# Where x, the turned attention output and the big scratch begin relative to the weight slots

**Trace summary.** One profiled execution on the slowest core, in us unless ns is written; L12 is line 12 of the kernel. 1 busy time (PEld: TensorE's weight loads), 2 busy tenths in 40 slices (PEclk: granted clock), 3 DMA queues, 4 the chain that ended last, 5 costly groups with the idle time before them and its releaser, 6 DMA issues. The chain is left out here.

```text
span 2345.6 us, 32826 instructions
## 1 busy us (share of the span) xinstructions
PE 2246.2 (96%) x14070; PEld 1930.2 (82%) x14070; DVE 1482.8 (63%) x1880; ACT 1019.0 (43%) x1236; POOL 0.2 (0%) x4
## 2 busy tenths in 40 slices
PE   6998989999998999999999999999999999999997
PEld 3765667777786878999889877999988988789997
DVE  4777543333346567655778767675678777767576
ACT  4255442112225346434574445443556534445354
POOL 0000000000000000000000000000000000000000
PEclk9999989999998999999999999999999999999999
DMA  8540034444423252455655554455555555455552
GB/s 329 198 162 1 19 143 173 176 162 189 162 101 115 90 144 73 163 197 199 222 191 206 189 183 144 180 196 186 196 196 193 194 184 202 147 177 184 189 191 106
DMA packets 61704, 389.97 MB, mean 166 GB/s; under 512 B 6640, under 2 KB 11128, under 8 KB 16376
## 3 DMA queue, kind: packets, MB, share of 16 engines
q1 hardware_dynamic: 61560, 387.88, 45.6%
HBM read 386.79 MB, written 1.06 MB: 165 GB/s over the span
## 5 line engine op out<-in xcount | busy, mean ns | idle before, releaser
L1688 DVE TENSOR_TENSOR w_lo<-raw,w_hi 128x2048 fp32r<-128x2048 f32 x300 | 683.1, 2290 | 483.2 <-ACT w_hi L1222 481.2
L1222 ACT ACTIVATE w_hi<-raw 128x2048 fp32r<-128x2048 f32 x300 | 571.7, 1914 | 686.3 <-PE PS L516 348.0
L514 PE MATMUL PS<-x_hi_lo,w_hi 128*128 128x256 f32 (+1 forms) x2112 | 638.3, 302 | 16.6 <-DVE w_lo L1688 8.1
L515 PE MATMUL PS<-x_hi_lo,w_lo 128*128 128x256 f32 (+1 forms) x2112 | 634.6, 300 | 0.0
L516 PE MATMUL PS<-x_hi_lo,w_hi 128*128 128x256 f32 (+1 forms) x2048 | 609.3, 298 | 0.0
L514 PEld LDWEIGHTS PS<-x_hi_lo,w_hi 128*128 128x128 f32 x2112 | 399.2, 189 | 45.2 <-issue 23.9
L515 PEld LDWEIGHTS PS<-x_hi_lo,w_lo 128*128 128x128 f32 x2112 | 399.9, 189 | 16.4
L516 PEld LDWEIGHTS PS<-x_hi_lo,w_hi 128*128 128x128 f32 x2048 | 386.9, 189 | 14.2
L514 PE MATMUL PS<-w_hi,x_hi_lo 128*128 128x512 f32 (+1 forms) x800 | 319.7, 400 | 22.4 <-DVE w_lo L1688 11.5
L516 PE MATMUL PS<-w_lo,x_hi_lo 128*128 128x512 f32 (+1 forms) x800 | 315.1, 394 | 0.0
L515 PE MATMUL PS<-w_hi,x_hi_lo 128*128 128x512 f32 (+1 forms) x800 | 314.8, 393 | 0.0
(11 more groups left out here) (308 smaller groups left out, 2131.1 us busy)
## 6 DMA issues: line engine op xcount, KB each, us to landing
raw<-chunks_in SPq DMA_DIRECT2D x348, 1024.0 KB, 4.8
bias_ring<-brows_in SPq DMA_DIRECT2D x32, 256.0 KB, 5.0
G<-nrows_in SPq DMA_DIRECT2D x2, 1536.0 KB, 6.7
BIG<-rel_in SPq DMA_DIRECT2D x4, 512.0 KB, 7.6
free_b<-rel_in SPq DMA_DIRECT2D x4, 512.0 KB, 7.9
tabt<-tabs_in SPq DMA_DIRECT2D x1, 1280.0 KB, 10.5
X<-x_in SPq DMA_DIRECT2D x1, 1024.0 KB, 8.7
X<-ctx_in SPq DMA_DIRECT2D x1, 1024.0 KB, 10.8
```

Source lines behind the costliest of these rows:

```text
L514: pe.matmul(o, lhs[0], rhs[0], start=start, stop=False, **more)
L515: pe.matmul(o, lhs[1], rhs[0], start=False, stop=False, **more)
L1222: act.activation(w_hi[:, i % HI_RING, :], ring[:, n % RING, :], ACT.Copy).then_inc(*hi_ready.now(n))
L1688: dve.tensor_tensor(w_lo[:, c % RING, :], ring[:, c % RING, :], w_hi[:, i % HI_RING, :].bitcast(F32), ALU.subtract).then_inc(*lo_ready.now(c))
```

**Starting point.**

- median of 3 runs: 2352.18 us (2349.44 to 2352.38)
- span of the profiled execution: 2345.6 us
- TensorE matmul busy: 2246.2 us, 96%, 14070 instructions
- TensorE weight load busy: 1930.2 us, 82%
- VectorE busy: 1482.8 us, 63%
- ScalarE busy: 1019.0 us, 43%
- DMA, mean: 166 GB/s

**Computes.**

```python
# first block, each of 2 layers
x = x + g_a * (y_x @ w_out[l])
x = x + g_f * swiglu(modulate(rms_norm(x, norm_ffn_g[l]), sh_f, sc_f), ffn_w_in[l], ffn_w_out[l])
...
# second block, each of 2 layers
z = h @ w_in[i] + b_in[i]
...
merged = jax.nn.sigmoid(gm) * (y_m @ w_bm[i]) + jax.nn.sigmoid(gr) * (y_r @ w_br[i])
x = x + merged @ w_out[i]
h2 = rmsnorm(x, norm2_g[i])
x = x + jnp.square(jax.nn.relu(h2 @ w_ff1[i] + b_ff1[i])) @ w_ff2[i] + b_ff2[i]
h3 = rmsnorm(x, norm3_g[i])
x = x + jax.nn.sigmoid(h3 @ w_pe_gate[i]) * (p[i] @ w_pe[i])
```

**Modification.** Two constants and two views: the halves of x begin at float 64 of their tiles rather than 112, in block 0 (width 512) at 64 rather than 0, the turned attention output of the second layer (`yT_na`) at 64 rather than 0, and the feed-forward's parts of the big scratch at its float 0 rather than 48. Relative to the weight slots that is 256 bytes mod 512 for all of them; before it was 448 for x (width 256) and the scratch's feed-forward parts, and 0 for x in width 512 and for `yT_na`. The turned output of the first layer (`y4T`) stays at 0; the turned outputs of the second block's branches (`ymT`, `yrT`) and layer 0's hidden values in the scratch stay at 256.

```diff
-X_AT = 112
-FF_AT = 48
+X_AT = 64
+FF_AT = 0
...
-        hT = {4: pair_of((xhi_, xlo_), 512, KD), 2: pair_of((xhi_[:, X_AT:], xlo_[:, X_AT:]), 256, KD)}
+        hT = {4: pair_of((xhi_[:, X_AT:], xlo_[:, X_AT:]), 512, KD), 2: pair_of((xhi_[:, X_AT:], xlo_[:, X_AT:]), 256, KD)}
         hT_b = pair_of((xhi_[:, X_AT + 2048:], xlo_[:, X_AT + 2048:]), 256, KD)
...
-        yT_na = pair_of((xhi_[:, 0:2048], xhi_[:, 2048:4096]), 256, 8)
+        yT_na = pair_of((xhi_[:, X_AT:X_AT + 2048], xhi_[:, X_AT + 2048:X_AT + 4096]), 256, 8)
```

**Effect.** The edit cost 1.1% of the run time.

The change made the kernel slower. Four runs of it have a median of 2379.68 us (2379.45 to 2383.07), four of the kernel before 2352.19 us (2349.44 to 2352.38): ratio 1.0109, 95% interval 1.0084 to 1.0134, or 27 us.

What follows compares the result with a forecast made beforehand. The prediction took TensorE to bound the kernel nearly everywhere. Gains of 1.3 us (attention's output product) and 1.5 us (activations as weights), with 0 for the rest, made 2352 - 3 = 2349 us, range 2323 to 2384.

Steps and rivals of the forecast that it cites:

- TensorE bounds the kernel, and only the pitch of matmuls can change.: Whole kernel: TensorE is busy 96% of the span; no instruction is added or removed, so only start-to-start times can change.
- Layer 0's 512-column products gain nothing.: Block 0's products with x moving from offset 0 to 256: 230 against 229 ns in the trace, so no gain.
- The attention's output product gains 7 ns a matmul, 1.3 us.: Its 192 matmuls, moved from offset 0 to 256, were to gain about 7 ns each, 1.3 us in all.
- The matmuls with x as weights gain about 1 ns, 1.5 us.: Some 1,500 matmuls with activations as weights, from offset 448 to 256, were to gain about 1 ns each, 1.5 us.
- About 7,000 matmuls of 256 columns go to 256 bytes at 113 ns, a change of "0 as likeliest": Products moving x or scratch, offset 448 to 256: at most 6 ns each to win, 0 taken as likeliest.
- One pair, 230 against 229 ns: Trace evidence with 512 columns: scratch at offset 256 took 230 ns, x at 0 took 229, read as no difference.
- The other, 232 against 233.5 ns: Trace evidence with activations as weights: offset 256 took 232 ns, 448 took 233.5, read as nearly no difference.
- A third stretch: Trace window at 1512 us, offset 448, with 53 matmul records in 6 us; read as showing that offset isn't all.
- The rival in the same text: Reads meet at 256: these 7,000 matmuls take 120 ns, 49 us more, 2401 us; slower by over 0.2% had 0.28.

**Why the prediction was wrong.**

The forecast was 2349 us; the kernel took 2379.68 us against 2352.19. The main cause of the 27 us: some 7,000 matmuls that move 256 columns of x or of the scratch went from 448 to 256 bytes (mod 512) beyond the slots that hold the split weights, and there each takes 120 to 121 ns from start to start (its pitch), where it took 113.3 (scratch) or 115.5 (x, on average). That is 43 us. The matmuls that hold x as weights give back 3.5 us and shorter waits some 6 us, which leaves about the 32 us by which the two profiled spans differ. The medians differ by 27.5: the profiled execution of the kernel before was, by an estimate from its span, some 5 us faster than its median.

**TensorE bounds the kernel, and only the pitch of matmuls can change.** Right. The others' busy times stayed within 0.6 us, and TensorE's grew by 38.2 us.

**Layer 0's 512-column products gain nothing.** Right: 227 ns before and after, since 0 and 256 bytes are the same for them.

**The attention's output product gains 7 ns a matmul, 1.3 us.** Wrong: its 192 matmuls went from distance 0 to 256 and stayed at 120.0 ns. With 96 matmuls at each distance and nothing else running, 0 and 256 gave 120.0 ns, and 192 and 448 gave 113.3: the pattern has a period of 256 bytes. The trace before had shown that distance 0 was slow, and gave no reason to expect 256 to be fast.

**The matmuls with x as weights gain about 1 ns, 1.5 us.** Right in direction, sized at less than half: they went from 229.5 to 227.4 ns, 3.5 us.

**About 7,000 matmuls of 256 columns go to 256 bytes at 113 ns, a change of "0 as likeliest".** This is the step that failed: the term was put at nothing, and it measured 43 us of busy TensorE. The evidence for flatness came from matmuls of 512 columns. One pair, 230 against 229 ns, compared distance 256 with 0, two places that the pattern makes equal. The other, 232 against 233.5 ns with the activations as weights, did compare 256 with 448, but in a form where 448 is the slower place. The evidence from 256 columns was 120 ns at 0 against 113 at 448; it said that the form is sensitive and that 448 can be a good place. A third stretch, at 448 and as slow as the first by its count of 53 records, was rightly taken as a sign that distance isn't all: it ran at 117.8 ns, the second pitch that this distance shows. Leaving 448 should have been priced as a likely loss. The 107 ns that the prediction gives 256 columns, as the bound of a gain, was reached in no run. The rival in the same text had the outcome at its exact pitch, 120 ns for these matmuls, but its price of 49 us and time of 2401 us were too high. It charged 7 ns to every one of them, while some stretches already ran at 117 to 118 ns before (those that move x averaged 115.5), and it left out the matmuls with x as weights and the waits. TensorE's busy time grew by 38.2 us, the median time by 27.5.

What shows that the distance is the cause: with the weight slots alone moved by 320 bytes, x and scratch untouched, the second block's 256-column feed-forward products returned from 120 to 113.3 ns and layer 1's to 117.8; the kernel took 2361.53 us, as layer 0's 512-column matmuls had come to 448 bytes and rose from 227 to 233.3 ns. With everything moved together by 192 bytes, so that every distance stayed, the pitch stayed at 120 and the kernel took 2384.09 us in one run. With only the scratch's parts back at 448 bytes their products took 113.3 ns while x's stayed at 120, and the kernel took 2368.29 us: 14 us over the kernel before, about half of the loss undone. In a sweep with VectorE and ScalarE idle, blocks of 96 matmuls gave 120.0 ns at 256 bytes and 113.3 at 448. That the distance matters is shown. Why the lost cycles depend on it, whether by two reads that meet or otherwise, is not.

The Trainium skill, "SBUF — State Buffer", section "SBUF: two separate sides", says that "PE, ACT, and DVE's dedicated pair never wait on anyone". For TensorE against the other engines the runs agree with it: with the others idle the pitches were the same 113.3 and 120.0 ns as in the kernels. For TensorE's own two reads, of weights and of moving operand, the sweep gives reason to doubt it: with everything else unchanged the pitch ran from 113.3 to 120.0 ns by where the two operands begin. That one read waits for the other there is one reading, and not shown.

"TensorE: Matmul & The Clock Gate" in the Trainium skill, section "Back-to-back issue gap", gives N / 2.4 + 2.5 ns for an isolated matmul on the full clock, 109.2 ns for 256 columns as an estimate. No block of 256 columns here came under 113.3 ns.

Left open: why distance 448 settles at 113.3 ns in some stretches and at 117.8 in others. In the kernel before, two neighbouring products of one operand show both, and with the weight slots moved layer 1 settled at 117.8 where the second block settled at 113.3.

**What to carry to other kernels.**

Where TensorE is the bound and every matmul brings its own weights, the distance mod 256 bytes between the moving and the stationary operand is a parameter worth a sweep: the moving operand 64 bytes short of the weights took 113.3 ns for 256 columns (117.8 in some stretches) against 120.0 when level. The same distance costs 512-column matmuls (233.3 against 226.7 ns), so each form needs its own offset, and an offset found for one form shouldn't be set for all. Before arguing that a quantity is flat, check that the points compared aren't equal by symmetry.

**What the runs showed of the hardware.**

- The pitch of fp32r matmuls with a new weight tile each depends on where moving and stationary operand begin relative to each other, with a period of 256 bytes. For 256 columns: 120.0 ns at 0, 117.8 at 64 bytes, 118.6 at 128, 113.3 at 192 and 448, where 117.8 occurs as well.
- At the granted clock of 1.00 (2.4 GHz) these are 288 and 272 cycles for 256 columns, and 544 (226.7 ns) and 560 (233.3 ns) for 512: at 448 bytes, against 256, a matmul is 16 cycles shorter with 256 columns and 16 cycles longer with 512. Why the sign turns isn't shown.
- At 448 bytes a run of 256-column matmuls settles to one of two pitches and keeps it until a pause or matmuls of another kind come between. In the kernel before, the same stage of the second block runs twice, in two layers, both times at 117.8 ns up to a pause of 1.25 us; after it one went on at 113.3 ns and the other at 117.8.
